# Normalised rows scaled by ScalarE, half of the latents' transposes made in the contexts' stages, inner products moved to rounds two and three of the latents' recurrence

### Which function is being tuned?

```python
h_ctx = rmsnorm(ctx, p['norm1_pre']) * (1.0 + m_ctx[1]) + m_ctx[0]
cols = h_ctx @ p['w_in'][:, HY_COLS + STATE_LO:HY_COLS + STATE_HI]
ctx_states = rwkv_context_states(cols, p, zero_state)      # two directions
h = rmsnorm(x, p['norm1_pre']) * (1.0 + m_lat[1]) + m_lat[0]
mixed, _ = token_mixer_2(h, p, ctx_states)                 # h @ w_in, hyena, two recurrences, w_out
x = x + m_lat[2] * rmsnorm(mixed, p['norm1_post'])
...
# one step of the recurrence, with y read out for the latents alone
sa = jnp.einsum('bhij,bhj->bhi', S, a_t)
S = S * w_t[:, :, None, :] + sa[..., None] * b_t[:, :, None, :] + v_t[..., None] * k_t[:, :, None, :]
y = jnp.einsum('bhij,bhj->bhi', S, inp[5])
...
x = x + m_lat[5] * rmsnorm(expert_choice_moe(h2, p), p['norm2_post'])   # 16 experts
```

### What was edited?

ScalarE instead of GpSimd scales the latents' rows in `context_phase`; TensorE then transposes the first half of each row tile there. The first recurrence's input stage scales and splits those two quarters. `project_phase` transposes only the other two, splits its first weight tile in halves, begins its first chunk on four of eight slices and waits for the other quarters in the middle; all eight state steps run behind chunks. In the latents' recurrences the third kind of products leaves round nought and is made in rounds two and three, copied by ScalarE in rounds five and six and masked by GpSimd. One set of PSUM banks in `context_phase` moves.

```diff
 class Normed:
+    def early(self, q):
+        t, half = q // 2, q % 2
+        return self.xn[:, t, 4 * P * half:4 * P * half + 4 * P].rearrange("p (k n) -> p k n", k=4)
+    def act_rows(self, act, t):
+        act.wait_ge(self.S["n_inverse"], 1)
+        self.nc.scalar.activation(self.xn[:, t], self.src[:, t], ACT.Copy, scale=self.g.ss[:, 6 + t:7 + t]).then_inc(self.S["normed"], 1)
...
-def feature_product(g, nc, pe, S, i0, n_chunks, x, banks=4, after={}):
+def feature_product(g, nc, pe, S, i0, n_chunks, x, banks=4, after={}, second_half=None):
...
-            w = split_pair(g, pe, i, KC)
+            w = split_pair(g, pe, i, KC, second_half and n == 0)
...
         for k in range(KC):
+            if second_half and n == 0 and k == KC // 2:
+                split_pair(g, pe, i, KC)
+                pe.wait_ge(second_half, 2)
...
 # context_phase
-        units = UnitKeys(nc, g, I, S, sb, z[:, 4:8], (5, 6))
+        units = UnitKeys(nc, g, I, S, sb, z[:, 4:8], (5, 2))
...
             feature_product(g, nc, pe, S, i0, 9, g.xt2, after={7: units.pe_sums, 8: units.pe_back})
+            pe.wait_ge(S["normed"], TT)
+            for t in range(TT):
+                normed.pe(pe, 2 * t, 6 + t)
...
-            normed.pool(pool)
             pool.wait_ge(S["keys_mixed"], PAIRS)
...
                 if k == 2:
+                    normed.act_rows(act, 0)
                     act.wait_ge(S["keys_mixed"], PAIRS)
                     units.act_squares(act)
                 if k == 3:
+                    normed.act_rows(act, 1)
                     units.act_root(act)
...
 # project_phase
-            for n in range(max(4, FIRST_STATES)):
-                if n < 4:
-                    normed.pe(pe, n)
-                if n < FIRST_STATES:
-                    states.pe_step(pe, n)
-            pe.wait_ge(S["n_xt"], 4)
+            normed.pe(pe, 1)
+            normed.pe(pe, 3)
+            pe.wait_ge(S["first_lo"], 1)
...
-                            {11: turn, 13: spectrum, 18: key_sums, 21: lambda pe: back(pe, 0), 24: last})
+                            {11: turn, 13: spectrum, 18: key_sums, 21: lambda pe: back(pe, 0), 24: last}, second_half=S["n_xt"])
...
-            split_hi(nc, g, act, i0)
-            normed.act_hi(act, 0, (S["n_scaled"], 1))
-            normed.act_scale(act, 1)
-            normed.act_hi(act, 1, (S["n_act_scaled"], 1))
-            normed.act_hi(act, 2, (S["n_scaled"], 2))
-            normed.act_scale(act, 3)
-            normed.act_hi(act, 3, (S["n_act_scaled"], 2))
+            wait_tile(g, act, i0)
+            for (w, hi, lo), done in zip(first_halves(g, i0), (S["first_hi"], g.hi_done)):
+                nc.scalar.copy(hi, w).then_inc(done, 1)
+            act.wait_ge(S["n_turned"], 1)
+            normed.act_scale(1, halves[0], 1).then_inc(S["act_scaled"], 1)
+            act.wait_ge(S["act_scaled"], 1)
+            normed.act_hi(1, halves[0]).then_inc(S["n_hi"], 1)
+            act.wait_ge(S["dve_scaled"], 1)
+            normed.act_hi(3, halves[1]).then_inc(S["n_hi"], 1)
...
-            normed.dve_scale(dve, 0)
-            move(-1)
-            normed.dve_scale(dve, 2)
-            normed.dve_lo(dve, 0)
-            split_lo(nc, g, dve, i0)
-            for q in range(1, 4):
-                normed.dve_lo(dve, q)
+            dve.wait_ge(S["first_hi"], 1)
+            for h, (w, hi, lo) in enumerate(first_halves(g, i0)):
+                if h:
+                    dve.wait_ge(g.hi_done, g.stream.rank[i0] + 1)
+                v.tensor_tensor(lo, w, hi.bitcast(F32), ALU.subtract).then_inc(g.tiles_split if h else S["first_lo"], 1)
+            dve.wait_ge(S["n_turned"], 2)
+            normed.dve_scale(3, halves[1], 3).then_inc(S["dve_scaled"], 1)
+            for n, q in enumerate((1, 3)):
+                dve.wait_ge(S["n_hi"], n + 1)
+                normed.dve_lo(q, halves[n]).then_inc(S["n_xt"], 1)
...
 # recurrence_inputs, the contexts' first direction alone (normed is set)
+                elif normed:
+                    pe.wait_ge(S["x_scaled"], TT)
...
+                    if normed:
+                        act.wait_ge(S["x_scaled"], TT)
+                        normed.act_hi(0, normed.early(0)).then_inc(S["x_hi"], 1)
...
+                if q == 2 * TT and normed:
+                    normed.act_hi(2, normed.early(2)).then_inc(S["x_hi"], 1)
...
+            if normed:
+                for t in range(TT):
+                    normed.dve_scale(2 * t, normed.early(2 * t), 6 + t).then_inc(S["x_scaled"], 1)
...
+            if normed:
+                for t in range(TT):
+                    dve.wait_ge(S["x_hi"], t + 1)
+                    ch.add(normed.dve_lo(2 * t, normed.early(2 * t)))
...
 # recurrence_chunks
-        n_raw = 96 if ctx_only else 160
+        n_raw = 96 if ctx_only else 128
...
+        def inner(q, e):
+            return ps[:, 2 * q + e, 384:448].rearrange("p (k n) -> p k n", k=2)
...
+            def within(q, e):
+                t, h4 = its[q]
+                for k in range(2):
+                    for c in range(4):
+                        half, tok_c = slice(HD * e, HD * e + HD), slice(P * t + CH * c, P * t + CH * c + CH)
+                        mm = mm_(inner(q, e)[group(c), k], bk[half, 2 * h4 + k, 1, tok_c], ar[half, 2 * h4 + k, 1, tok_c], start=True, stop=True)
+                return mm
...
-                        for kind in range(2 if ctx_only else 3):
+                        for kind in range(2):
...
-                                    elif kind == 1:
+                                    else:
                                         mm = mm_(out[:, 64:128], bb[:, 0], a[:, 0:2], start=True, stop=True)
-                                    else:
-                                        mm = mm_(out[:, 128:160], bb[:, 1], a[:, 1], start=True, stop=True)
...
                 elif r == 8:
+                    if not ctx_only:
+                        pe.wait_ge(S[f"inner{q}"], 2)
...
+                if r in (2, 3) and not ctx_only:
+                    mm = within(q, 3 - r)
                 mm.then_inc(S[f"pe{q}"], 1)
...
+                if r in (5, 6) and not ctx_only:
+                    e = r - 5
+                    nc.scalar.copy(raw[:, q, 2 * e:2 * e + 2, 128:160], inner(q, e)).then_inc(S[f"inner{q}"], 1)
...
+                for q in range(NQ):
+                    pool.wait_ge(S[f"inner{q}"], 2)
+                    own_raw = raw[:, q, :, 128:160]
+                    tt(own_raw, own_raw, g.masks[:, d, 128:160].unsqueeze(1).to_broadcast([P, 4, CH]), ALU.mult).then_inc(S["inner_raw"], 1)
...
+                        dve.wait_ge(S["inner_raw"], q + 1)
                         ins = v.tensor_tensor(g2c(q), slots(q, r)[:, :, HD:wide], raw[:, q, :, 128:160], ALU.add)
...
-FIRST_STATES = 2
+FIRST_STATES = 0
```

More of the change, by code:

```diff
@@ L275, with __init__ @@
 class Normed:
-    def __init__(self, nc, g, S, src, xn, j, more=()):
+    def __init__(self, nc, g, S, src, xn, j):
         self.nc, self.g, self.S, self.src, self.xn, self.j = nc, g, S, src, xn, j
-        self.quarters = [g.xquarter[:], *more]
-    def quarter(self, q):
-        return self.quarters[q % len(self.quarters)]
+    def early(self, q):
+        t, half = q // 2, q % 2
+        return self.xn[:, t, 4 * P * half:4 * P * half + 4 * P].rearrange("p (k n) -> p k n", k=4)
     def act_squares(self, act):
@@ L307, in pool, with pe @@
                                          ).then_inc(self.S["normed"], 1)
-    def pe(self, pe, q):
+    def pe(self, pe, q, bank=None):
         t, half = q // 2, q % 2
+        bank = q if bank is None else bank
         for k in range(4):
             kk = 4 * half + k
-            mm = self.nc.tensor.transpose(self.g.ps[:, q, k * P:k * P + P], self.xn[:, t, kk * P:kk * P + P], self.g.ident[:])
+            mm = self.nc.tensor.transpose(self.g.ps[:, bank, k * P:k * P + P], self.xn[:, t, kk * P:kk * P + P], self.g.ident[:])
         mm.then_inc(self.S["n_turned"], 1)
@@ L318, in place, with dve_scale @@
         return self.g.xt2[part][:, 4 * half:4 * half + 4, P * t:P * t + P]
-    def dve_scale(self, dve, q):
+    def dve_scale(self, q, out, bank):
         g = self.g
-        dve.wait_ge(self.S["n_turned"], q + 1)
-        if q >= len(self.quarters):
-            dve.wait_ge(self.S["n_xt"], q - len(self.quarters) + 1)
         for k in range(4):
             kk = 4 * (q % 2) + k
-            ins = self.nc.vector.tensor_scalar(self.quarter(q)[:, k], g.ps[:, q, k * P:k * P + P], g.scale[:, self.j, kk:kk + 1],
+            ins = self.nc.vector.tensor_scalar(out[:, k], g.ps[:, bank, k * P:k * P + P], g.scale[:, self.j, kk:kk + 1],
@@ L328, in dve_scale, with act_scale @@
                                                g.shift[:, self.j, kk:kk + 1], ALU.mult, ALU.add)
-        ins.then_inc(self.S["n_scaled"], 1)
-    def act_scale(self, act, q):
+        return ins
+    def act_scale(self, q, out, bank):
         g = self.g
-        act.wait_ge(self.S["n_turned"], q + 1)
```

(41 more changed lines are left out.)

### Where does the old version spend its time?

The page is one execution under the profiler, slowest core; times in us unless marked ns, Lnnn a source line. Parts: engine busy times, 40 slices in busy tenths (PEclk is TensorE's granted clock), DMA queues, the critical chain, the costliest instruction groups (busy, mean ns, idle before and its releaser), DMA issues. The chain is left out here.

```text
span 2204.6 us, 36600 instructions
## 1 busy us (share of the span) xinstructions
PE 1713.3 (78%) x16048; PEld 1155.5 (52%) x16048; DVE 835.4 (38%) x1247; ACT 642.1 (29%) x1039; POOL 217.2 (10%) x216
## 2 busy tenths in 40 slices
PE   8999988979999977897889966666566565555664
PEld 8997987868878856786679721111111111111111
DVE  6654447665755666776656520000000000000001
ACT  5434445654424355434453220000000000000001
POOL 0100013520301122002430000000000000000000
PEclk9999998999999978898989988877888888888787
DMA  8664832337745522352216689999999999999997
GB/s 253 211 230 152 258 119 81 105 134 232 243 154 204 168 83 80 93 173 91 79 43 215 267 357 428 427 428 428 428 428 428 427 428 428 427 428 427 427 428 304
DMA packets 184304, 592.25 MB, mean 269 GB/s; under 512 B 11475, under 2 KB 146690, under 8 KB 159442
## 3 DMA queue, kind: packets, MB, share of 16 engines
q1 hardware_dynamic: 180376, 585.23, 68.9%
q10 hardware_dynamic: 3770, 4.68, 0.8%
HBM read 584.83 MB, written 5.06 MB: 268 GB/s over the span
## 5 line engine op out<-in xcount | busy, mean ns | idle before, releaser
L3725 PE MATMUL ps<-ex_ring,ex_xe 128*32 128x512 f32 x1728 | 279.0, 780 | 193.7 <-DMA ex_ring<-in_exp_w 193.7
L193 DVE TENSOR_TENSOR split_lo<-ring,split_hi 128x2048 fp32r<-128x2048 f32 (+1 forms) x126 | 293.6, 2331 | 197.0 <-ACT split_hi L186 196.3
L222 PE MATMUL ps<-xt_hi,split_hi 128*128 128x256 f32 x984 | 284.2, 289 | 11.7 <-DVE xt_lo L351 5.6
L3829 DVE TENSOR_TENSOR ex_hid<-ps,ex_silu 128x512 f32<-128x512 f32 x16 | 11.1, 691 | 722.9 <-PE ps L3725 722.9
L186 ACT CAST split_hi<-ring 128x2048 fp32r<-128x2048 f32 (+1 forms) x126 | 238.4, 1896 | 147.0 <-PE ps L224 120.1
L223 PE MATMUL ps<-xt_lo,split_hi 128*128 128x256 f32 x984 | 279.1, 284 | 0.0
L224 PE MATMUL ps<-xt_hi,split_lo 128*128 128x256 f32 x984 | 279.1, 284 | 0.0
L3725 PEld LDWEIGHTS ps<-ex_ring,ex_xe 128*32 128x32 f32 x1728 | 53.8, 126 | 411.9 <-DMA ex_ring<-in_exp_w 303.2
L222 PEld LDWEIGHTS ps<-xt_hi,split_hi 128*128 128x128 f32 x984 | 188.4, 191 | 23.5 <-issue 14.5
L222 PE MATMUL ps<-split_hi,xt_hi 128*128 128x256 f32 (+1 forms) x560 | 176.4, 315 | 17.1 <-DVE split_lo L193 7.5
L223 PEld LDWEIGHTS ps<-xt_lo,split_hi 128*128 128x128 f32 x984 | 188.3, 191 | 1.2 <-issue 1.2
(11 more groups left out here) (755 smaller groups left out, 2673.2 us busy)
## 6 DMA issues: line engine op xcount, KB each, us to landing
ex_ring<-in_exp_w SPq DMA_DIRECT2D x155, 2048.0 KB, 49.2
ring<-in_exp_w SPq DMA_DIRECT2D x36, 2048.0 KB, 48.9
ring<-in_w_in SPq DMA_DIRECT2D x55, 1024.0 KB, 5.3
ring<-in_ffn_w_gate SPq DMA_DIRECT2D x22, 1024.0 KB, 7.2
ring<-in_ffn_w_up SPq DMA_DIRECT2D x22, 1024.0 KB, 5.6
ring<-in_ffn_w_down SPq DMA_DIRECT2D x22, 1024.0 KB, 5.0
ring<-in_mod_w SPq DMA_DIRECT2D x16, 1024.0 KB, 5.6
ring<-in_w_out SPq DMA_DIRECT2D x8, 1024.0 KB, 5.0
```

Source lines behind the costliest of these rows:

```text
L193: eng.tensor_tensor(g.wlo[:, s % H, 0:n], g.ring[:, i % R, 0:n], g.whi[:, s % H, 0:n].bitcast(F32), ALU.subtract).then_inc(g.tiles_split, 1)
L222: nc.tensor.matmul(out, lhs[0], rhs[0], start=start, stop=False, skip_group_check=shared)
L3725: mm = mm_(ps[32 * q:32 * q + 32, 4 + u, :], xe[:, k % 2, k // 2], w[:, 512 * q:512 * q + 512], start=k == 0, stop=k == KC - 1)
L3829: v.tensor_tensor(hid[:], ps[:, 5, :], silu[:], ALU.mult).then_inc(S["hid"], 1)
```

### What were the times without the change?

| what | value |
|---|---|
| median of three runs | 2207.71 us (2205.33 to 2210.52) |
| the profiled execution's own time | 2206.47 us |
| its span in the profile | 2204.6 us |
| TensorE busy | 1713.3 us, 78% |
| VectorE busy | 835.4 us, 38% |
| ScalarE busy | 642.1 us, 29% |
| GpSimd busy | 217.2 us, 10% |
| share of the chain that ended last: DMA | 39% |
| mean granted TensorE clock | 0.89 |

### What happened to the run time?

Run time went down by 0.64%.

The changed kernel takes 2193.86 us (median of 4 runs, 2191.35 to 2195.81); the kernel before, measured beside it, 2209.11 us (2205.33 to 2211.79). The ratio is 0.9936, with a 95% interval of 0.9921 to 0.9951. By the ratio that is 14.1 us less, between 10.8 and 17.5; the two medians themselves lie 15.2 us apart. This text goes by the ratio. The profiled execution took 2195.81 us, with a span of 2194.0 us. It is the slowest of the four, while the profiled one of before, with 2206.47 us, lies under its median; so the two traces differ by only 10.6 us.

The account below looks back on a forecast made before the run. The prediction took the DMA-bound stream of experts' weights as fixed, its start set by chains between engines upstream: 2.5 - 0.3 + 4.6 + 2.6 = 9.4 us gained, so 2198.3 us, range 2193.5 to 2203.5.

Parts of the forecast that it names:

- A microsecond saved ahead of the stream of experts' weights: Last 944 us, DMA engines 0.98 busy: the stream can't shrink, but starts earlier by whatever the stages before it save.
- Contexts' projection: Input stage of the contexts: VectorE's delay of about 3.3 us goes, eight transposes are added; net 2.5 us gained.
- The one of 1.99 us: VectorE operation in the contexts' projection, 0.48 us alone, said to take 1.99 us while GpSimd scales rows.
- Contexts' recurrences: First recurrence of the contexts: two scalings and two splits added where VectorE and ScalarE mostly wait; 0.3 us lost.
- Latents' projection: First chunk ends 6.7 us earlier; two state steps at 0.8 us each and the clock's later rise cost; net 4.6 gained.
- Latents' recurrences: Two recurrences: round nought loses about 2.2 us, later rounds give 0.9 back; 1.3 us gained each, 2.6 in all.
- The strongest way to the other side: Late tile for chunk fourteen and delayed signals in both recurrences lose 10 and 5 us, giving 2213 us; slower 0.03.

### Why was the prediction right, and where a size was off?

The forecast was 2198.3 us, 9.4 us less, with a range of 2193.5 to 2203.5; measured were 2193.86 us and 14.1 us less (10.8 to 17.5). The direction and the places were right. The gain was undersized by a third.

The main cause of the 14 us is no single one: three stages that are chains between engines each became about 3 to 5 us shorter. They are the contexts' projection (4.8 us by the two traces), the latents' projection (5.2 us) and the latents' two recurrences (2.7 us by the two traces, 3.6 as a mean of all profiled executions). Undoing one at a time gave the stage its length back: 35.8 us for 31.3 with the rows on GpSimd, 117.8 for 113.6 with the old projection, 129.9 for 125.4 with the products back in round nought; the whole kernel then took 2197.0, 2196.5 and 2198.0 us. The intervals of the ratios overlap with the changed kernel's, so it is the stages that carry the proof.

**A microsecond saved ahead of the stream of experts' weights is one at the end.** Right. The stream took 979.0 us before and 979.1 after, with the DMA engines 0.98 busy in the 944 us before the end in both, and it only began 10.7 us earlier (1214.9 for 1225.6).

**Contexts' projection, 2.5 us forecast, 4.8 measured.** This is the term that was mis-sized. The forecast took 3.3 us of delay in VectorE, gone when ScalarE scales the rows, less 0.8 for eight added transposes. The delay was right: beside GpSimd's 6.8 us of scaling four of VectorE's operations took 1.1 to 1.2 us instead of 0.35 or 0.48, 3.0 us more in sum, and the key norms came 3.0 us late. The one of 1.99 us that the forecast named is not among them; it began 0.18 us after the scaling had ended, beside a product of keys on GpSimd, and beside the same product an operation of the changed kernel takes 1.98 us. The GPSIMD Engine Reference of the Trainium skill (section 1, Specifications) says that GpSimd shares its SBUF interfaces with VectorE, with contention for instructions in a 2-port mode or with two SBUF inputs; this case agrees that VectorE slows down beside GpSimd; which mode its operations were in, no trace shows. The transposes cost nothing, as they run while VectorE scales the keys: without them the stage took 31.2 us for 31.3. What the sum left out is that TensorE, idle for 2.97 us while it waited for the norms, made its next products at the lower clock, in 3.78 us instead of 1.99. So the gain is 3.0 + 1.8 us. With some 1.4 us of unused transposes put into that wait in the kernel before, and the norms no earlier, the products took 1.99 us and the stage 34.1 us for 36.1. TensorE: Matmul & The Clock Gate of the Trainium skill (Part 1, What's actually happening) says that the clock is gated at half rate by default and released by activity; the idle stretch and the 0.50 behind it agree.

**Contexts' recurrences, 0.3 us lost.** Too small to be seen. They took 113.0 us before and 114.0 after, but the executions scatter from 111.0 to 114.0 with and without the added work. The first direction, which holds all of that work, took 55.1 us before and 55.2 after.

**Latents' projection, 4.6 us forecast, 5.2 measured.** Right in size, with two errors that cancel. The forecast let the first chunk end 6.7 us earlier and took off 1.6 us for two moved state steps and 0.5 for the clock. The first product started where it was forecast, 2.4 us into the stage; the stop in the middle was 0.96 us, not 1.4; and the first chunk ended 7.9 us into the stage rather than 8.9, with the clock back at its higher level after the stop. That is 7.7 us earlier than before. Against that the two moved state steps and a wait of 0.55 us for a state cost 2.3 us. Of the two halves of this part, the start on half a tile is the smaller: without it the first chunk ended 2.7 us later and the last chunk began 2.1 us later. The stage took only 0.6 us more (114.1 for 113.6), because in the changed kernel's execution TensorE's granted clock fell to 0.50 in the last chunk, which cost 1.5 us, and in the other it did not. With everything of this part back as before the last chunk began 5.8 us later, and the stage, again without that fall, took 117.8 us. So the rest of this part, above all the two quarters made in the contexts' stages, is worth the larger share, some 3.7 us of 5.8; the place of the two state steps was not undone by itself.

**Latents' recurrences, 2.6 us forecast, 2.7 by the two traces, 3.6 as a mean.** The forecast took 2.2 us off round nought, where TensorE makes the products of all pairs, and gave 0.9 back in the later rounds, in each direction. Round nought lost 3.7 us in the first direction (9.1 to 5.4) and 3.1 in the second (9.4 to 6.3), not 2.2. A third of the products went, and in the first direction more than a third of the time, of which the idle time marked as issue was part (3.8 us before, 2.6 after); what causes that idle time stays open. About 0.9 us came back in the later rounds of the first direction, as forecast: its rounds up to the last state transition are 2.75 us shorter. In the second 1.4 us came back. The rounds together are 4.5 us shorter, and the two stages by the two traces only 2.7; the rest lies in their stretches ahead of and behind the rounds, which scatter. That the sum came so near to 2.6 is in part luck.

**The strongest way to the other side**, a kernel of 2213 us, since a weight tile comes late to the latents' projection and the moved products delay signals in both recurrences. The tile did come late: ScalarE waited 4.9 us for it, a wait absent before. It cost nothing: TensorE shows no wait for it in that stage, and the chunks around it follow at the steps of before. Nor does TensorE wait for a signal that the moved products delay; at them it shows 0.7 us of idle time marked as issue.

### What carries over to other kernels?

Where an engine waits for a short chain of others, count the wait and also what it does to TensorE's clock: here 3 us of idleness cost another 1.8 us behind it, and 1.4 us of unused transposes saved it. Work given to GpSimd for being idle can be the dearest place for it, if VectorE is in the chain; the same rows cost ScalarE two calls of about 1.2 us. And a head start at the beginning of a stage is to be followed chunk by chunk to its end: here 2.1 of 2.7 us reached the last chunk, and the stage's length alone, with a fall of the clock in one of the two executions, showed 0.6.

### What did the runs show of the hardware?

- TensorE's granted clock fell from 1.00 to 0.50 (2.4 to 1.2 GHz) in the last chunk of the latents' projection, with TensorE busy without a gap in the windows ahead of it. What stood right ahead were eight matmuls with 8 rows of input, and products of a single row. It happened in five executions of seven, and the same products stood ahead in the other two; what decides it is not shown. The last chunk took 1.3 to 1.5 us longer for it.
- The first chunk's matmuls came at steps of 0.21 us until 897 us and of 0.12 us after a stop of 0.96 us: the granted clock was 0.52 in the windows until the stop, and 1.00 in it and behind it.
- TensorE's granted clock showed 1.00 while TensorE was idle for 2.97 us, and 0.50 over the products behind. With 1.54 us of idleness behind 1.36 us of transposes it stayed at 1.00.
- Round nought with 256 matmuls, of 64 by 32 weights and 64 moving columns, took 5.7 us wholly at 0.50 of the clock, and 5.4 and 5.0 us wholly at 1.00. With 384 it took 8.7 us wholly at 0.50. For these small products the clock mattered little, and their number much.
